# Conformer stage of a two-block transformer: three tensor passes moved from GpSimd to VectorE, two pairs of weight units interleaved on TensorE, six convolution taps moved from VectorE to TensorE

**Profile.** How to read it: one execution, slowest core, us unless ns; L and a number is a source line. 1 busy time by engine, 2 the same in 40 slices (tenths; PEclk the granted TensorE clock), 3 DMA queues, 4 the chain that set the end, 5 groups by cost and what they waited for, 6 DMA issues and landing times.

```text
span 2928.8 us, 34258 instructions
## 1 busy us (share of the span) xinstructions
PE 2786.8 (95%) x11819; PEld 2101.6 (72%) x11819; DVE 1642.2 (56%) x2246; ACT 1196.6 (41%) x1924; POOL 182.1 (6%) x165
## 2 busy tenths in 40 slices
PE   8999998999989989999979889999997998999999
PEld 6777786888867666888856457888875554788887
DVE  4444426776255746776239945554374676465532
ACT  4333324444243544444236544333243555433321
POOL 0000000000000000000026610000000222000000
PEclk9999999999999999999989889999997999999999
DMA  4222232333322112333312113333333000233332
GB/s 143 79 72 75 76 94 72 93 93 91 97 77 72 56 53 66 95 97 90 92 52 61 51 50 93 93 93 93 93 96 88 15 22 15 64 94 93 93 93 93
DMA packets 419615, 229.32 MB, mean 78 GB/s; under 512 B 7940, under 2 KB 411469, under 8 KB 419405
## 3 DMA queue, kind: packets, MB, share of 16 engines
q1 hardware_dynamic: 418172, 225.18, 26.2%
q10 hardware_dynamic: 1360, 3.08, 0.3%
HBM read 226.14 MB, written 2.10 MB: 78 GB/s over the span
## 4 chain that ended last, share of the span: by engine, by line
PE 83%; DVE 11%; ACT 4%; issue 1%; POOL 1%; DMA 1%; DVEq 0%; ACTq 0%; POOLq 0%; SPq 0%
PE lin L744 21%; PE lin L745 21%; PE lin L746 21%; DVE con_a L2384 2%; DVE w_lo L1939 2%; PE stat L760 2%; PE att L1002 1%; PE lin L1041 1%; PE att L873 1%; PE att L837 1%; PE att L838 1%; PE att L836 1%; ACT w_hi L1355 1%; PE lin L1064 1%; DVE n_sm L2293 1%
## 5 line engine op out<-in xcount | busy, mean ns | idle before, releaser
L1939 DVE TENSOR_TENSOR w_lo<-raw,w_hi 128x1024 fp32r<-128x1024 f32 x427 | 527.6, 1236 | 656.4 <-ACT w_hi L1355 642.4
L1355 ACT ACTIVATE w_hi<-raw 128x1024 fp32r<-128x1024 f32 x427 | 452.3, 1059 | 781.8 <-PE lin L746 691.5
L744 PE MATMUL lin<-xh,w_hi 128*128 128x512 f32 x1872 | 751.4, 401 | 10.1 <-POOL xl L675 6.8
L745 PE MATMUL lin<-xl,w_hi 128*128 128x512 f32 x1872 | 742.4, 397 | 0.0
L746 PE MATMUL lin<-xh,w_lo 128*128 128x512 f32 x1872 | 742.3, 397 | 0.0
L744 PEld LDWEIGHTS lin<-xh,w_hi 128*128 128x128 f32 x1872 | 352.7, 188 | 106.6 <-issue 15.0
L745 PEld LDWEIGHTS lin<-xl,w_hi 128*128 128x128 f32 x1872 | 353.0, 189 | 87.6 <-issue 3.6
L746 PEld LDWEIGHTS lin<-xh,w_lo 128*128 128x128 f32 x1872 | 352.8, 188 | 86.2
L744 PE MATMUL lin<-ffn_hi,w_hi 128*128 128x512 f32 x704 | 279.1, 396 | 0.0
L745 PE MATMUL lin<-ffn_lo,w_hi 128*128 128x512 f32 x704 | 279.1, 396 | 0.0
L746 PE MATMUL lin<-ffn_hi,w_lo 128*128 128x512 f32 x704 | 279.1, 396 | 0.0
(11 more groups left out here) (359 smaller groups left out, 3813.1 us busy)
## 6 DMA issues: line engine op xcount, KB each, us to landing
raw<-in_ffn_w_up SPq DMA_DIRECT2D x176, 512.0 KB, 3.8
raw<-in_ffn_w_down SPq DMA_DIRECT2D x64, 512.0 KB, 3.6
raw<-in_a_w_in SPq DMA_DIRECT2D x48, 512.0 KB, 3.8
raw<-in_ffn_w_down SPq DMA_DIRECT2D x32, 384.0 KB, 3.1
raw<-in_conv_w_pw SPq DMA_DIRECT2D x24, 512.0 KB, 3.9
raw<-in_nsa_w_in SPq DMA_DIRECT2D x21, 512.0 KB, 3.7
raw<-in_a_w_out SPq DMA_DIRECT2D x16, 512.0 KB, 3.5
raw<-in_w_kv SPq DMA_DIRECT2D x16, 512.0 KB, 3.8
```

What stands on the lines that cost most here:

```text
L744: pe.matmul(bank, w_hi[s][:, k, :], h, start=start and k == 0, stop=False)
L745: pe.matmul(bank, w_hi[s][:, k, :], l, start=False, stop=False)
L1355: act.activation(w_hi[s][:, :, :], raw[s][:, :, :], ACT.Copy).then_inc(hi_done[s], 1)
L1939: dve.tensor_tensor(w_lo[s][:, :, :], raw[s][:, :, :], w_hi[s][:, :, :].bitcast(F32), ALU.subtract).then_inc(lo_done[s], 1)
```

**Old kernel.**

| what | value |
|---|---|
| median of 3 runs | 2929.95 us (2926.81 to 2932.71) |
| profiled execution, its own time | 2930.64 us, span 2928.8 us |
| busy share of the span: TensorE, VectorE, ScalarE, GpSimd | 95%, 56%, 41%, 6% |
| 1340 to 1490 us, feed-forward: TensorE busy share, granted clock | 100%, 1.00 |
| 1510 to 1520, 1520 to 1530 us, entry: granted clock | 0.85, 0.50 |
| 1560 to 1600 us, convolution: VectorE busy, granted clock | 39.26 of 40 us, 1.00 |
| 1674 to 1680, 1680 to 1690 us, LayerNorm: granted clock | 0.50, 0.62 |
| first `y` of z starts | 1693.84 us |
| one matmul of a unit in the chain of waits | 0.43 us at clock 0.50, 0.24 us at clock 1.00 |
| sums of the LayerNorm on TensorE: two matmuls of L1115, sixteen of L760 | 2.08 us, 10.14 us |
| diagonals of a chunk, 6 activations of L1721 | 1.85 us |
| VectorE own taps of the last chunk, L2384: 6 and 7 in a row | 4.00 us, 4.60 us |
| six TensorE taps of chunk 6 (clock 1.00), 12 matmuls of L1109 | 5.32 us |

**Reference program.**

```python
x = x + rms_norm(conv_ffn(...), ffn_norm_post[1])        # end of layer 4
h = rmsnorm(x, mix_norm_g[0])
x = x + conformer_conv(h, ...)                           # layer 5

def conformer_conv(h, w_pw1, b_pw1, w_dw, b_dw, ln_g, ln_b, w_pw2, b_pw2):
    u = h @ w_pw1 + b_pw1
    a, gate = jnp.split(u, 2, axis=-1)
    u = a * jax.nn.sigmoid(gate)
    u = causal_dwconv(u, w_dw, b_dw)                     # 31 taps per channel
    u = jax.nn.silu(layernorm(u, ln_g, ln_b))
    return u @ w_pw2 + b_pw2
```

**Change tried.** GpSimd loses three passes: the addition of the update to x at the end of layer 4, the low parts `xl` at the entry, and the low parts `con_zl`. VectorE does them now, each interleaved with the pass that makes `y`. The squares of x move from the Conformer's start to the end of ScalarE's `project_out`. A new function `beside` runs two units side by side on TensorE, the second `lag` chunks behind the first: at the Conformer's entry (lag 2) and for the first two outputs of the output projection (lag 3). In the last chunk six of VectorE's taps go to TensorE; ScalarE builds six more diagonals for them between its third and fourth scaled taps.

```diff
 GpSimd
             if run[3]:
                 elsewhere(pre)
-                add_update()
+                elsewhere(upd)
             if run[4]:
-                low_parts()
+                elsewhere(pre)
+                elsewhere(pre)
...
-                for c in range(DC):
-                    n = pre.next()
-                    pool.wait_ge(xh_ready, n)
-                    pool.tensor_tensor(con_zl[:, c, :], con_t[:, c % 2, :], con_zh[:, c, :].bitcast(F32), ALU.subtract).then_inc(xl_ready, 1)
 TensorE
+            def beside(hi, lo, fresh, lag, sums=False):
+                two = [(units.take(), banks.take()) for _ in range(2)]
+                def chunk(which, c):
+                    (s, t), (b, bt) = two[which]
+                    if c == 0:
+                        pe.wait_ge(lo_done[s], t + 2)
+                        pe.wait_ge(bank_free[b], bt + 1)
+                    pe.wait_ge(*fresh(c))
+                    pe.matmul(lin[b][:, :], w_hi[s][:, c, :], hi[:, c, :], start=c == 0, stop=False)
+                    pe.matmul(lin[b][:, :], w_hi[s][:, c, :], lo[:, c, :], start=False, stop=False)
+                    done = pe.matmul(lin[b][:, :], w_lo[s][:, c, :], hi[:, c, :], start=False, stop=c == DC - 1)
+                    if c == DC - 1:
+                        done.then_inc(unit_done[s], 1)
+                for c in range(DC + lag):
+                    if c < DC:
+                        if sums:
+                            sum_square(c == 0, c == DC - 1)
+                        chunk(0, c)
+                    if c >= lag:
+                        chunk(1, c - lag)
...
+                    more = MORE_TAPS if c == DC - 1 else 0
...
+                    for k in range(more):
+                        j = PE_TAPS + POOL_TAPS + k
+                        if k == 0:
+                            pe.wait_ge(c_diag, c + 2)
+                        done = pe.matmul(att[:, c % 3, :], con_d[:, (c + 1) % 2, k, :], con_u[:, c % 2, j:j + T],
+                                         start=False, stop=k == more - 1)
...
-                    output(xh, xl, (UC,), xs)
-                    output(xh, xl, (UC,))
+                    if c == 0:
+                        beside(xh, xl, lambda k: (xl_ready, xs + k + 1), 2)
+                    else:
+                        output(xh, xl, (UC,))
+                        output(xh, xl, (UC,))
...
-                project(con_zh, con_zl, (UC,), DC, lambda k: (xl_ready, first_ + k + 1))
+                beside(con_zh, con_zl, lambda k: (xl_ready, first_ + k + 1), 3)
+                project(con_zh, con_zl, (UC,), DC - 2)
 ScalarE
+                        if k == 3 and c == DC - 1:
+                            act.wait_ge(c_conv, c)
+                            for m_ in range(MORE_TAPS):
+                                done = act.activation(con_d[:, (c + 1) % 2, m_, :], c_("ident"), ACT.Copy,
+                                                      scale=col("conv_w_dw_2", c + (PE_TAPS + POOL_TAPS + m_) * DC))
+                            done.then_inc(c_diag, 1)
 VectorE, entry
-                scaled(gain, g0)
+                dve.wait_ge(x_ready, (upd.n + 1) * DC)
+                for c in range(DC + 1):
+                    if c < DC:
+                        if c >= 2:
+                            dve.wait_ge(xl_ready, pre.last())
+                        dve.scalar_tensor_tensor(y[c % 2][:, :], x[:, c, :], col(gain, g0 + c), rs[:, :], ALU.mult, ALU.mult).then_inc(y_ready, 1)
+                    if c:
+                        dve.wait_ge(xh_ready, pre.next())
+                        dve.tensor_tensor(xl[:, c - 1, :], y[(c - 1) % 2][:, :], xh[:, c - 1, :].bitcast(F32), ALU.subtract).then_inc(xl_ready, 1)
...
-                    if then is not None:
+                    if then is not None or normed is not None:
                         dve.wait_ge(t_ready, n)
                         dve.tensor_tensor(x[:, c, :], x[:, c, :], y[c % 2][:, :], ALU.add).then_inc(x_ready, 1)
 VectorE, convolution and z
-                own = CW - PE_TAPS - POOL_TAPS
+                    own = CW - PE_TAPS - POOL_TAPS - (MORE_TAPS if c == DC - 1 else 0)
...
-                for c in range(DC):
-                    n = pre.next()
-                    dve.wait_ge(xl_ready, n - 2)
-                    dve.scalar_tensor_tensor(y[c % 2][:, :], con_y[:, c, :], col("conv_ln_g_2", c), rs[:, :], ALU.mult, ALU.mult).then_inc(y_ready, 1)
+                for c in range(DC + 1):
+                    if c < DC:
+                        if c >= 2:
+                            dve.wait_ge(c_z, c - 1)
+                        dve.scalar_tensor_tensor(y[c % 2][:, :], con_y[:, c, :], col("conv_ln_g_2", c), rs[:, :], ALU.mult, ALU.mult).then_inc(y_ready, 1)
+                    if c:
+                        dve.wait_ge(xh_ready, pre.next())
+                        dve.tensor_tensor(con_zl[:, c - 1, :], con_t[:, (c - 1) % 2, :], con_zh[:, c - 1, :].bitcast(F32), ALU.subtract).then_inc(xl_ready, 1)
```

More of the change, by code:

```diff
@@ L52 @@
 POOL_TAPS = 10
+MORE_TAPS = 6
 NH, NG, HD = 16, 4, 64
@@ L668, in _ @@
             pool.memset(eps[:, :], EPS).then_inc(eps_set, 1)
-            def low_parts(hi=xh, lo=xl):
-                for c in range(DC):
-                    n = pre.next()
-                    pool.wait_ge(xh_ready, n)
-                    pool.tensor_tensor(lo[:, c, :], y[c % 2][:, :], hi[:, c, :].bitcast(F32), ALU.subtract).then_inc(xl_ready, 1)
-            def add_update():
-                for c in range(DC):
-                    pool.wait_ge(t_ready, upd.next())
-                    pool.tensor_tensor(x[:, c, :], x[:, c, :], y[c % 2][:, :], ALU.add).then_inc(x_ready, 1)
             def elsewhere(counter):
@@ L1098, in conformer @@
             def conformer():
-                xs = norm_x()
+                for c in range(DC):
+                    sum_square(c == 0, c == DC - 1)
+                xs = pre.n
+                for c in range(DC):
+                    pre.next()
                 def taps(c):
@@ L1106, in taps @@
                         pe.wait_ge(c_y, c - 2)
+                    more = MORE_TAPS if c == DC - 1 else 0
                     for k in range(PE_TAPS):
-                        j = k
-                        done = pe.matmul(att[:, c % 3, :], con_d[:, c % 2, k, :], con_u[:, c % 2, j:j + T],
-                                         start=k == 0, stop=k == PE_TAPS - 1)
+                        done = pe.matmul(att[:, c % 3, :], con_d[:, c % 2, k, :], con_u[:, c % 2, k:k + T],
+                                         start=k == 0, stop=k == PE_TAPS - 1 + more)
+                    for k in range(more):
[4 more added lines that the diff above has]
+                                         start=False, stop=k == more - 1)
                     done.then_inc(c_conv, 1)
@@ L1269, in ffn @@
                 else:
[L1270 to L1289, removed]
+                    beside(xh, xl, lambda k: (xl_ready, first_ + k + 1), LAG, True)
                 with rounds(pe, FC - 1, (units, 2), (banks, 2)):
@@ L1379, in gained_x, with project_out @@
                 square(x[:, at(c), :], apart=not isinstance(c, int))
[L1381 to L1394, removed]
+            def project_out(hT, nu, final=False, then=None, first=0, between=(), table=True, normed=False):
                 if table:
@@ L1421, in project_out @@
                             split_next()
+                if normed:
+                    for c in range(DC):
+                        act.wait_ge(x_ready, (upd.n + 1) * DC + c + 1)
+                        square(x[:, c, :])
+                    act.wait_ge(sq_used, squares.last())
+                    inverse_rms(D)
+                    for c in range(DC):
+                        pre.next()
+                        act.wait_ge(y_ready, ys.next())
+                        act.activation(xh[:, c, :], y[c % 2][:, :], ACT.Copy).then_inc(xh_ready, 1)
             def residual_out(nu, final=False, then=None):
@@ L1705, in conformer @@
             def conformer(final):
-                norm_x()
                 act.preload_act_table_set(SIGMOID)
@@ L1882, in ffn @@
                 if kind == 1:
-                    project_out(ffn_hT, 3, final, ("kv_norm", 0) if layer == 0 else None, between=(3, 5))
+                    project_out(ffn_hT, 3, final, ("kv_norm", 0) if layer == 0 else None, between=(3, 5), normed=layer == 1)
                     upd.next()
@@ L1945, in norm_x @@
                 dve.wait_ge(rs_ready, rss.next())
-                scaled(gain, g0)
[L1948 to L1951, removed]
-                        dve.wait_ge(xl_ready, n - 2)
-                    dve.scalar_tensor_tensor(y[c % 2][:, :], x[:, c, :], col(gain, g0 + c), rs[:, :], ALU.mult, ALU.mult).then_inc(y_ready, 1)
+                dve.wait_ge(x_ready, (upd.n + 1) * DC)
[7 more added lines that the diff above has]
```

(12 more changed lines are left out.)

**Estimate beforehand.** TensorE bounds the surrounding layers but waits at the entry and in z for a VectorE, ScalarE and GpSimd chain; VectorE bounds the convolution between. Savings of 7.3 (entry), 1.0, 1.5, 5.1 and 2.9 sum to 17.8 us: 2912 us, range 2906 to 2919.

**After the run.** New time over old: 0.9928, so faster.

The kernel after takes 2909.40 us (median of 4 runs, 2904.29 to 2911.89), against 2930.55 us before in the same session; the ratio is 0.9928 with a 95% interval of 0.9916 to 0.9940, so it is faster by 17.6 to 24.6 us. Its profiled execution took 2904.29 us with a span of 2902.5 us: the fastest of the four, so the difference between the two spans (26.3 us) is more than the change is worth. The stretch that the change touches can be compared directly. From the sum over the last output of layer 4 to the fourth residual of the output projection it lasted 239.40 us before and 219.50 us after, 19.9 us less, which agrees with the medians.

A forecast was written before the change was run, and what follows sets the result against it.

The forecast's parts named there:

- The update of x on VectorE saves 2.4 us: Entry: adding the update takes 14.4 us; on VectorE, chunks of 0.70 + 0.69 us and a 0.1 gap make 12.0.
- The low parts save 3.2 us: Entry: the low parts take 15.4 us; sixteen VectorE operations at about 0.76 us make 12.2.
- Side by side, the first `con_u` comes 2.2 us earlier behind the last low part, and later waits take back 0.5: Entry: from 8.4 us, about 21 matmuls left (5 us) plus 1.2 for weights' low part; a later second split costs 0.5.
- The six taps are worth 1.0 us, as GpSimd's sum ends last: Last chunk: taps are 4.0 us of VectorE, but GpSimd's sum, pushed back some 0.3, lets `con_y` start about 1676.3, not 1677.21.
- A TensorE kept at full clock shortens the sums of the LayerNorm by 1.5 us: Before the LayerNorm: TensorE idles less; sums partly ran at half clock; full clock saves up to 3.3 us, 1.5 counted.
- z saves 5.1 us and the two outputs behind it 2.9: z: 19.1 us becomes 14.0 at 1.5 a chunk; behind it, side by side leaves 15 matmuls instead of 27, 2.9 saved.
- The forecast's own terms, 7.3 and 3.5 us: Behind z: 27 more matmuls took 7.3 us; side by side 15 remain, 3.5 us, or more at half clock.
- The sum of 17.8 us: Whole change: the total saving forecast from the entry, last chunk, LayerNorm sums and z, giving 2912 us.

**Why the prediction was right.**

The forecast was 2912 us, between 2906 and 2919, and faster with a chance of 0.94. Measured were 2909.40 us, a ratio of 0.9928 (0.9916 to 0.9940).

**The main cause.** At the entry of the Conformer and in z, TensorE waits for a chain through VectorE, ScalarE and GpSimd. Adding the update to x, forming the low parts of the entry and forming z took 14.44 + 15.36 + 19.07 = 48.9 us before and 11.20 + 11.26 + 13.09 = 35.6 us after: 13.3 of the 19.9 us by which the change shortened the part of the program that it touches (from the last sum of layer 4 to the fourth output of the projection, 239.40 us before). With the two units of each place put back one after the other, and all else kept, the kernel still took 2911.61 us (ratio 0.9938), with these three lengths unchanged.

**What made the chain long.** GpSimd's pass takes about 1.27 us where VectorE's takes 0.69, but that alone is not the cause. Before, `y` was a VectorE pass reading two SBUF tensors, and where it met a GpSimd pass it took about 1.75 us instead of 0.75 (three of the eight in each of the three places); GpSimd's addition to x in turn took up to 1.71 us instead of 1.26. With the second operand of `y`, the inverse root mean square, in PSUM instead of SBUF, and GpSimd still doing all three passes, `y` took 0.75 us throughout, GpSimd 1.27 to 1.28, and the three lengths came to 39.1 us. Giving each chunk its own slice instead of a ring of two buffers left 42.5 us, as in the update and the low parts the two engines then took turns at about 1.68 us a chunk. Both together gave 35.1 us and 2913.82 us (ratio 0.9954), with no pass moved from GpSimd. So the change removed two things at once: the exclusion of the two engines, and the waits for a ring of two. On VectorE a pair of passes takes 1.39 us a chunk.

The Trainium skill ("SBUF — State Buffer", section Who interferes with whom) says that a VectorE instruction with two SBUF inputs contends with a GpSimd instruction that reads SBUF, and one with at most one SBUF input, outside VectorE's 2-port modes, does not. The traces agree: 0.75 against 1.75 us for `y` with two SBUF inputs, and 0.75 us beside GpSimd with one. The Trainium skill ("SBUF — State Buffer", section Summary: rules for kernel authors) has the second of the two fully blocked until the first finishes. Here a pair took 1.68 us, less than the 0.75 + 1.27 = 2.02 us of two passes end to end: with a slice for each chunk, a `y` ended 0.55 us behind the GpSimd pass before it, and the next GpSimd pass 1.13 us behind that `y`. So some 0.2 and 0.14 us of the two passes overlap with the other one; whether that is their start-up alone, with the data fully blocked, these records do not show. The Trainium skill ("GPSIMD Engine Reference", section Elementwise — side-by-side cycle accounting) puts a two-input addition of 2048 elements a partition at 1.96 times VectorE's time; with 512 elements it was 1.27 / 0.69 = 1.84 times here.

**Point by point.**

- *The update of x on VectorE saves 2.4 us*: it saved 3.24. A pair was priced at 0.70 + 0.69 + a gap of 0.1 us; the gap does not exist, as the next `y` starts before the addition has ended (1497.20 us against 1497.28), and a pair takes 1.39 us.
- *The low parts save 3.2 us*: they saved 4.10, for the same reason.
- *Side by side, the first `con_u` comes 2.2 us earlier behind the last low part, and later waits take back 0.5*: 2.89. Behind the last low part some 19 matmuls were left where 21 were estimated, and the next weights' low part held `con_u` back by about 0.8 us (from the end of the last matmul at 1526.21 to 1527.04 us) where 1.2 was counted. With the units put back one after the other the length grew by 1.14 us, which is the interleaving's part; with the units side by side it was 4.92 and 5.52 us in two kernels alike up to there, so this part is known to about 0.6 us. The other 1.75 us is, by the traces, TensorE's clock: before, it was fed in bursts with idle gaps of 0.8 us, and about nine of the 27 matmuls behind the last low part, those until 1533.84 us, still ran at half clock (1.2 GHz, 0.43 us each instead of 0.23, about 1.8 us more); in the kernel after TensorE was kept busy from 1512.55 us on and ran at full clock (2.4 GHz) from about 1517 us, before the last low part came at 1521.52. No run isolated that, and bursts alone did not keep the clock down: with a slice for each chunk and GpSimd still in the chain TensorE also had idle gaps, and ran at full clock from 1521.25 us, before the last low part at 1528.75. From the first to the last `con_u` 0.73 us were lost, where 0.5 was counted.
- *The six taps are worth 1.0 us, as GpSimd's sum ends last*: 0.61 (the forecast's own times, 1677.21 and 1676.3, make 0.9). The step was right in kind, VectorE stood idle for 2.46 us behind GpSimd, but the six new diagonals on ScalarE pushed GpSimd's sum back by 0.72 us (from 15.57 to 16.29 us behind the last `con_u`) and not 0.3; with the taps and diagonals put back as they were it ended at 15.56 us again.
- *A TensorE kept at full clock shortens the sums of the LayerNorm by 1.5 us*: from the last `con_y` to the first `y` of z 1.41 us were saved. With the taps put back the sum over the last chunk took 2.08 us at half clock again, against 1.19, but this length differs by up to 1.1 us (15.92 to 16.99) among the kernels that keep the taps on VectorE, so the size is not settled; the two kernels with the taps on TensorE lie below all of them (15.22 and 15.66).
- *z saves 5.1 us and the two outputs behind it 2.9*: 5.98 and 2.83; putting the units back one after the other gave 1.94 of the latter back. The forecast's own terms, 7.3 and 3.5 us, differ by 3.8; it counted 2.9 without a price for the rest, and that came close.

The sum of 17.8 us was 2.1 us short of the 19.9 measured on this part. The VectorE pairs, which were priced with gaps, gave 2.6 us more than forecast and the first `con_u` 0.7; against that the taps gave 0.4 less, and 0.43 us were lost ahead of the update, where the last sum of layer 4 partly ran at half clock (1.55 us, 1.13 before), which the forecast did not count. That the total came as close as it did is in part these errors cancelling.

**The reason was incomplete.** The prediction took the length of the chain before as it stood and priced the VectorE passes that would replace it; it did not ask why the chain was so long. That chain held 1.75 us passes of VectorE, which stand in the before profile as the mean of 1118 and 1120 ns of `y` against 746 and 751 ns after. The move saved the time that it was to save, but in part for a reason that the prediction did not name, and one for which no pass had to be moved.

**What to carry to other kernels.**

Before moving a pass off GpSimd, compare the longest and the median time of the VectorE passes that run beside it: a pass that takes 0.75 us alone and 1.75 us next to GpSimd names the exclusion, and one operand moved to a free PSUM bank removes it: here 9.8 us of 48.9 in the chain, with `y` no slower for it. A ring of two between three engines is best judged together with that, since deeper buffers alone largely exchanged the wait for the exclusion (the chain lost 6.4 us with them alone, 13.8 with both). Interleaving two matmul groups over a slow producer paid more while the producer was slow (5.4 us of the whole part, some of it TensorE's clock) than once it was quick (2.8 us), so the two gains are not to be added.

**What was not expected of the hardware.**

VectorE's `scalar_tensor_tensor` of 128 by 512 float32 took about 746 ns alone and 1736 to 1802 ns beside a GpSimd `tensor_tensor` when both its tensors lay in SBUF, and 740 to 750 ns beside it when one lay in PSUM; the PSUM operand itself cost nothing. GpSimd's pass took 1259 to 1296 ns undisturbed, and 1694 to 1787 ns where such a VectorE pass held it up.
